# Turning the memory keys: transposes of bf16 copies in place of a second projection

**Profile.** How to read it: one execution, slowest core, us unless ns; L and a number is a source line. 1 busy time by engine, 2 the same in 40 slices (tenths; PEclk the granted TensorE clock), 3 DMA queues, 4 the chain that set the end, 5 groups by cost and what they waited for, 6 DMA issues and landing times.

```text
span 2710.4 us, 36190 instructions; the slowest of 8 cores (2673.8 to 2710.4 us)
## 1 busy us (share of the span) xinstructions
PE 2352.9 (87%) x13106; PEld 1208.0 (45%) x13266; DVE 751.7 (28%) x1452; ACT 614.3 (23%) x896; POOL 53.7 (2%) x104
## 2 busy tenths in 40 slices
PE   3879987858998799978999789796599999999998
PEld 2544544423443344433454334342266666666543
DVE  2322022200124422253223522335112121221233
ACT  2322234401133221332222321233111111011121
POOL 0000100000000000000000000000000000000000
PEclk9889989979999899999999899997699999999999
DMA  8886874242366364654556444665444745565653
GB/s 193 196 177 157 162 138 84 57 114 82 78 183 177 120 189 133 184 159 160 156 140 173 162 148 110 200 212 163 120 122 94 180 100 128 125 141 129 148 157 138
DMA packets 72952, 392.27 MB, mean 145 GB/s; under 512 B 8888, under 2 KB 15160, under 8 KB 43070
## 3 DMA queue, kind: packets, MB, share of 16 engines
q0 software_dynamic: 15296, 136.08, 28.1%
q1 hardware_dynamic: 57486, 253.87, 27.3%
HBM read 428.80 MB, written 97.65 MB: 194 GB/s over the span
## 4 chain that ended last, share of the span: by engine, by line
PE 73%; DMA 13%; DVE 6%; issue 4%; ACT 3%; another core or an unknown queue 2%; DVEq 0%; SPq 0%; ACTq 0%; POOL 0%; POOLq 0%
PE ps L435 67%; DMA s_hpl<-hps 2%; DMA s_xt<-xm 2%; DMA s_C0f<-sC 2%; DVE s_C0f L1373 2%; PE ps L773 2%; DVE s_gbc L1358 1%; PE ps L442 1%; PE ps L779 1%; DMA Cs<-s_C0f 1%; DMA s_W<-w_out 1%; DMA s_W<-w_in 1%; DMA np_<-s_nst 1%; DMA s_xt<-xp 1%
## 5 line engine op out<-in xcount | busy, mean ns | idle before, releaser
L435 PE MATMUL ps<-s_W,s_hT 128*128 128x512 bf16 x3076 | 705.7, 384 | 34.2 <-ACT s_ea L942 17.4
L435 PE MATMUL ps<-s_hT,s_W 128*128 128x384 bf16 x3456 | 596.3, 328 | 37.7 <-DVE s_hT L1093 22.6
L435 PEld LDWEIGHTS ps<-s_W,s_hT 128*128 128x128 bf16 x3168 | 306.3, 99 | 400.9 <-issue 60.7
L435 PEld LDWEIGHTS ps<-s_hT,s_W 128*128 128x128 bf16 x3456 | 338.9, 98 | 268.8 <-issue 50.6
L435 PE MATMUL ps<-s_W,s_hpl 128*128 128x512 bf16 x997 | 262.2, 422 | 84.1 <-DMA s_hpl<-hps 80.9
L435 PE MATMUL ps<-s_yt,s_W 128*128 128x384 bf16 x1536 | 274.4, 327 | 26.6 <-DMA s_yt<-yin 26.6
L1373 DVE SCALAR_TENSOR_TENSOR s_C0f<-s_C0f,s_dsall,ps 128x512 f32<-128x512 f32 x256 | 174.2, 742 | 206.2 <-PE ps L779 156.1
L435 PEld LDWEIGHTS ps<-s_yt,s_W 128*128 128x128 bf16 x1536 | 150.6, 98 | 126.8 <-issue 28.0
L435 PEld LDWEIGHTS ps<-s_W,s_hpl 128*128 128x128 bf16 x1024 | 105.6, 106 | 224.1 <-issue 134.4
L1060 ACT ACTIVATE s_bs<-ps 128x384 bf16<-128x384 f32 x144 | 70.7, 491 | 565.2 <-PE ps L435 565.2
L1462 DVE TENSOR_TENSOR s_bt<-ps,s_bs 128x384 f32<-128x384 f32 x96 | 53.5, 557 | 315.9 <-PE ps L435 315.9
(11 more groups left out here) (225 smaller groups left out, 1431.7 us busy)
## 6 DMA issues: line engine op xcount, KB each, us to landing
s_W<-w_in POOLq DMA_DIRECT2D x40, 2048.0 KB, 17.7
s_C0f<-sC SPq DMA_DIRECT2D x64, 1024.0 KB, 5.9
Cs<-s_C0f SPq DMA_DIRECT2D x64, 1024.0 KB, 5.1
s_yt<-yin SPq DMA_DIRECT2D x24, 768.0 KB, 5.0
s_yt<-yin SPq DMA_DIRECT2D x12, 1536.0 KB, 8.6
s_hpl<-hps SPq DMA_DIRECT2D x32, 512.0 KB, 4.1
s_xt<-xm SPq DMA_DIRECT2D x9, 1024.0 KB, 13.5
s_yt<-xm SPq DMA_DIRECT2D x9, 1024.0 KB, 5.1
```

Source lines behind the costliest of these rows:

```text
L435: ins = pe.matmul(out, lhsT=lhs[n], rhs=rhs[n], start=(n == 0), stop=(n == len(lhs) - 1))
```

**Old kernel.**

| | us |
|---|---|
| median of 3 runs | 2706.43 (2704.62 to 2712.03) |
| the profiled execution, its own time | 2711.93 |
| its span, the slowest of 8 cores | 2710.4 (cores from 2673.8) |
| TensorE (PE) matmuls busy | 2352.9 (87%) |
| VectorE (DVE) busy | 751.7 (28%) |
| ScalarE (ACT) busy | 614.3 (23%) |
| the chain that ended last | PE 73%, DMA 13%, DVE 6%, issue 4%, ACT 3% |

**Task.**

```python
def mem_kv(mem, g_mem, w_mem_kv):            # mem (4, 256, 2048), w_mem_kv (2048, 2048)
    kv = rmsnorm(mem, g_mem) @ w_mem_kv
    k, v = jnp.split(kv, 2, axis=-1)         # each (256, 1024): 4 heads of 256
    return (k.reshape(B, MEM_TOKENS, MEM_HEADS, MEM_HEAD_DIM),
            v.reshape(B, MEM_TOKENS, MEM_HEADS, MEM_HEAD_DIM))

def cross_attn(q, mem_k, mem_v):
    s = jnp.einsum('blhd,bmhd->bhlm', qh, mem_k.astype(q.dtype)).astype(jnp.float32) * (MEM_HEAD_DIM ** -0.5)
    a = jax.nn.softmax(s, axis=-1).astype(q.dtype)
    o = jnp.einsum('bhlm,bmhd->blhd', a, mem_v.astype(q.dtype))
```

**Patch.** For a key block the four `kt` groups of matmuls go away. The two `kv` groups are now drained twice, by ScalarE in float32 for the store and by VectorE into bf16 rows, in the tile Vp, which holds nothing else until the values of blocks 2 and 3 arrive. New `kt` steps, one behind `norm` 12 and one behind `stats` 14, turn these rows by four 128x128 transposes for each of the two token tiles into a bank of ring q, and VectorE copies the bank to KTp. The scores wait for the last two of these copies.

```diff
--- before.py
+++ after.py
@@ -38,7 +38,7 @@
             fill += [("cq", (t - 2) // 3, dc) for dc in range(8)]
         s += fill[0:3]
         fill = fill[3:]
-    s += fill + [("kv", 0), ("kv", 1), ("norm", 12), ("stats", 14), ("kv", 2), ("gate", 0), ("kv", 3), ("norm", 13),
+    s += fill + [("kv", 0), ("kv", 1), ("norm", 12), ("kt", 0), ("stats", 14), ("kt", 1), ("kv", 2), ("gate", 0), ("kv", 3), ("norm", 13),
                  ("stats", 15), ("gate", 7), ("wscale",)]
     after = {(0, 1): [("gate", 1)], (0, 3): [("norm", 14), ("stats", 16)], (0, 5): [("gate", 2)], (0, 7): [("norm", 15), ("stats", 17)],
              (1, 0): [("gate", 3)], (1, 2): [("norm", 16), ("stats", 18)], (1, 4): [("gate", 4), ("norm", 17)], (1, 6): [("gate", 5)],
@@ -481,14 +481,16 @@
                         pe.wait_ge(*drained(("norm", 11, 1)))
                     pe.wait_ge(s_W[wslot[wk]], wcount[wk])
                     for i in range(2):
-                        b = take(("kv", cb, i), nxt("p", 4), 1 if cb < 2 else 2)
+                        b = take(("kv", cb, i), nxt("p", 4), 2)
                         group(ps[b][:], [memhT[:, k, i * 128:(i + 1) * 128] for k in range(KC)], [w[:, k, :] for k in range(KC)]).then_inc(s_full[b], 1)
                         wlast[wk] = ("kv", cb, i)
-                    if cb < 2:
-                        for dt_ in range(4):
-                            b = take(("kt", cb * 4 + dt_), nxt("p", 4))
-                            group(ps[b][:, 0:256], [w[:, k, dt_ * 128:(dt_ + 1) * 128] for k in range(KC)], [memhT[:, k, :] for k in range(KC)]).then_inc(s_full[b], 1)
-                            wlast[wk] = ("kt", cb * 4 + dt_)
+
+                def kt(cb):
+
+                    for i in range(2):
+                        pe.wait_ge(*drained(("kv", cb, i)))
+                        b = take(("kt", cb, i), nxt("q", 2, 4))
+                        flip(b, [Vp[:, cb, i * 512 + c * 128:i * 512 + (c + 1) * 128] for c in range(4)]).then_inc(s_full[b], 1)
 
                 def gate(ch):
                     if ch < 7:
@@ -561,6 +563,8 @@
                         cq(step[1], step[2])
                     elif step[0] == "kv":
                         kv(step[1])
+                    elif step[0] == "kt":
+                        kt(step[1])
                     elif step[0] == "gate":
                         gate(step[1])
                     elif step[0] == "chain":
@@ -616,8 +620,8 @@
 
                 def mix_sc(i):
                     if i == 0:
-                        for dt_ in range(4, 8):
-                            pe.wait_ge(*drained(("kt", dt_)))
+                        for n in range(2):
+                            pe.wait_ge(*drained(("kt", 1, n)))
                     for hb in range(2):
                         b = take(("sc", i, hb), nxt("p", 4))
                         for hh in range(2):
@@ -1196,14 +1200,16 @@
                                           op=ALU.mult).then_inc(s_wpg, 1)
                     elif step[0] == "kv":
                         cb = step[1]
-                        if cb >= 2:
-                            for i in range(2):
-                                dve.wait_ge(*drained_once(("kv", cb, i)))
-                                evac(("kv", cb, i), Vp[:, i, (cb - 2) * 512:(cb - 1) * 512])
-                        else:
-                            for dt_ in range(4):
-                                key = ("kt", cb * 4 + dt_)
-                                evac(key, KTp[:, cb * 4 + dt_, :], ps[bank(key)][:, 0:256])
+                        for i in range(2):
+                            dve.wait_ge(*drained_once(("kv", cb, i)))
+                            evac(("kv", cb, i), Vp[:, i, (cb - 2) * 512:(cb - 1) * 512] if cb >= 2 else Vp[:, cb, i * 512:(i + 1) * 512])
+                    elif step[0] == "kt":
+                        cb = step[1]
+                        for i in range(2):
+                            b = bank(("kt", cb, i))
+                            dve.wait_ge(*full(("kt", cb, i)))
+                            dve.tensor_copy(out=KTp[:, cb * 4:cb * 4 + 4, i * 128:(i + 1) * 128],
+                                            in_=psb[b][:, 0:512].rearrange("p (c t) -> p c t", c=4)).then_inc(s_drn[b], 1)
                     elif step[0] == "gate":
                         ch = step[1]
                         b = bank(step)
```

**Predicted.** Not TensorE alone but the landing of weights, fetched into two alternating buffers, was taken to bound this stretch. Moving transfers into the empty 11.5 us gave about 12 us: 2706.4 - 12 = 2694.5 us, range 2686 to 2704 us.

**Outcome.** New time over old: 0.9964, so close to no change.

The changed kernel takes 2703.63 us (median of all 21 runs) beside 2711.36 us of the kernel before in the same comparison; the ratio is 0.9964, with a 95% interval of 0.9951 to 0.9977: about 9.7 us faster (6.2 to 13.3). Runs in which one die ran several per cent longer at a lower clock are left out of every ratio and every mean span. The profiled execution took 2704.94 us, its span is 2703.4 us on core 1.

The account below looks back on a forecast made before the run.

Parts of the forecast that it names:

- TensorE alone does not bound the kernel here: Where the change acts, TensorE also waits for weight blocks, 9.59 and 6.29 us; its work shrinks by some 15 us.
- The fourth block's request comes some 20 us earlier: The fetch of the fourth memory block's weights, requested at 173.15 us before, should be requested some 20 us earlier.
- The pooling block's request comes some 14 us earlier: The fetch of the first pooling-value weights, requested at 180.95 us before, should be requested some 14 us earlier.
- The transfers move forward into the empty 11.5 us: Both weight transfers move into about 11.5 us of unused DMA time and no further, the engines being full around it.
- What sets the start of the pooling projections is the landing of their weights: The pooling projections start when their weights land, not when TensorE's earlier work ends; the sum is about 12 us.
- The key evacuations move to VectorE, off the path: Draining the key blocks' results moves to VectorE and was expected off the path, so no time was counted.
- The transposes cost 1.2 us: The 16 transposes added on TensorE, at 0.074 us each, were put at 1.2 us.
- From there on the whole schedule follows: After the pooling projections start, all later work moves earlier with them, as TensorE orders it; about 12 us in all.
- The earlier weight traffic delays rows and stores that share the DMA engines: Strongest way to end slower: pooling weights land no earlier, TensorE's next products run at reduced clock; about 2712 us, slower 0.06.

**Why the prediction was right.**

The prediction gave 12 us (2694.5 us, from 2706.4 us, a ratio of 0.9956) and a range of 2686 to 2704 us. Measured was a ratio of 0.9964 (0.9951 to 0.9977), about 9.7 us. Its mechanism held up to the landing of the weights. The step from there to the start of the pooling projections did not hold, so that the total came this close to 12 us is in part luck.

The main cause is the earlier request of the next weights. A weight buffer can be filled again only when the last product from it is complete. Before, the second projection of the keys held the buffer of the second key block, and the DMA engines stood nearly idle for about 11.5 us because no one could ask for the fourth block. Without it the request comes 15.0 us after the start of the memory projection and not 32.2 us (means over the cores), the idle stretch is filled, and the pooling projections start at 59.9 us where they started at 64.2 us.

Two runs show it. With the 128 matmuls put back as work that nobody reads, ahead of that request, the request came at 28.4 us, about 5 us of the idle stretch and both waits for weights returned, and the ratio was 0.9994 (0.9979 to 1.0009): the gain was lost, though the banks and the evacuations stayed those of the changed kernel. With the same 128 matmuls behind the request, TensorE did about as much work as before the change, but in time in which it had been waiting; the mean over the eight cores was 2683.3 us beside 2681.7 us of the changed kernel on the same chip and 2690.5 us of the kernel before. By the slowest core this run has 0.9979 (0.9961 to 0.9998) and the changed kernel 0.9950 (0.9933 to 0.9967), so a loss of a few us is not ruled out; a loss of the whole 14 us is. The slowest core does not tell the two places apart either, as 0.9979 and 0.9994 lie in each other's intervals. The mean over the cores does: 7.2 us under the kernel before with the work behind the request (error 1.5 us), 0.1 us above it with the work ahead (error 1.4 us). Each is compared with the kernel before on its own chip; on the chip of the run with the work ahead, the changed kernel itself was not run.

Point by point:

- TensorE alone does not bound the kernel here: right. Removing 16.7 us of matmuls gave 9.7 us, and 14.3 us of them put back in another place cost 1.6 us on the mean of the cores, within the error of 1.9 us.
- The fourth block's request comes some 20 us earlier: right for the slowest core, 153.30 us where it was 173.15 us. It is 19.7 us on the mean of the four cores that reach the memory projection last, and 14.8 us on the other four.
- The pooling block's request comes some 14 us earlier: 9.8 us, 171.12 us where it was 180.95 us. The third block's products now reached TensorE ahead of their own weights (0.83 us of waiting) and ran at the lower of the two clocks at first (granted clock 0.50 from 161 to 166 us, 1.00 from 166 to 171 us): 9.50 us for 32 of them, where 31 of them had taken 6.85 us in the kernel before.
- The transfers move forward into the empty 11.5 us: right. The first product with the fourth block came 12.6 us earlier (177.82 us where it was 190.39 us), and the pooling weights landed at 191.4 us (issued at 171.12 us, 20.3 us to landing), where TensorE had waited for them until 207.27 us.
- What sets the start of the pooling projections is the landing of their weights: this is the step that failed. On core 1 they started at 199.77 us, 8.4 us after the landing and only 7.5 us sooner than before the change (on core 4); over the cores the start moved by 7.6 us on the four late ones and 0.9 us on the others, and not by 12 us. The stores of the keys, 256 KB each, had to share the DMA engines with the fourth block's weights, landed 35.7 to 36.2 us after issue in place of 2.1 to 9.1 us, and kept their staging tiles so long that ScalarE waited 23.52 us for one, VectorE came after ScalarE on the same bank, and TensorE waited 9.34 us for the bank. This wait stood on all eight cores, 7.6 to 9.5 us.
- The key evacuations move to VectorE, off the path: no run shows them on it. The evacuations that TensorE waits for in that chain are those of the values, which VectorE did before the change too, and with staging tiles of their own for the values the wait was gone while the key evacuations stayed on VectorE.
- The transposes cost 1.2 us: they were 2.2 us busy with 4.4 us of waits around them. It cost nothing that shows, since the third block's weights had not landed.
- From there on the whole schedule follows: only in part shown. The first 16 pooling products took 3.6 us on all cores, where they had taken 5.6 us on the mean, so the band products started 6.5 us sooner. At the states' recomputation the lead was 3.9 us in this execution and 9.8 us in another of the same kernel. How a start 4.3 us sooner becomes 9.7 us in all is not shown.
- The earlier weight traffic delays rows and stores that share the DMA engines: this was the reason why it might end slower. It took place, as those stores show, but it ate a part of the gain and not all of it.

The Trainium skill, DMA: Bandwidth & Descriptors, section "Issuing engines are not separate DMA queues", says that transfers run on the same 16 DMA engines and interleave, whichever engine issued them. The trace agrees: the stores were issued from SyncE and the weights from GpSimd, and on core 1 the stores took 35.7 to 36.2 us beside the weights, and 6.4 to 8.0 us in the run in which the fourth block's request was held back until they had landed (medians of 6.3 to 14.3 us over all cores there).

With staging tiles of their own for the values, that wait was gone, and the pooling part started 50.7 us after the memory projection in place of 57.7 us on the mean of the cores. The mean over the cores' spans fell by 3.0 us (2678.7 ± 1.4 beside 2681.7 ± 1.3), but the slowest core did not gain: 0.9961 (0.9945 to 0.9976) beside 0.9950. So the wait is shown to hold up the pooling part; what it costs in the time of the kernel stays open. The lead of 6.9 us at the pooling part was 2.0 us at the states' recomputation: ahead of that, TensorE waits for a load of its own (tile s_hpl), 25.2 us in place of 23.3 us on the mean of the cores, so a part of the lead is lost there.

The run that held the request until the third block was complete is no clean proof either way. It was to put the request back to where it had been, but put it to 30.7 us and the pooling block's directly behind it, and kept 0.9975 (0.9961 to 0.9989). It fits the main cause in this: the pooling part started 30.4 us after the request there, 32.0 us after it before the change and 32.1 us with the work put back ahead of it. In the changed kernel it is 44.9 us, where the chain behind the stores holds the start up, and 36.1 us with the values' own staging tiles: the transfers behind an earlier request take longer, and it gains less than it is earlier.

**What to carry to other kernels.**

Where weights are fetched into buffers in turn, look for the last product that holds a buffer, and ask what the DMA engines do until it ends: work ahead of that release costs time, while the same work behind it can be free. When a transfer moves forward, list what else is in flight at its new place, and who waits for those to land; here a store that nobody had waited for became a wait of 9 us for TensorE. A gain of a few us in one stage is read from the mean over all cores and from more than one execution: the time of the slowest core hides it, and the start times of two executions of one kernel differed by 2.2 us on the mean here.

**What the runs showed of the hardware.**

The spread between the cores is larger than the gain. In the profiled execution of the changed kernel the stretch from the first product of the states' recomputation (tile s_hpl) to the first product with tile s_yt took 1355.6 us on core 7 (558.0 to 1913.6 us) and 1375.2 us on core 1 (562.8 to 1938.0 us). Two cores of one execution, with the same instructions, differ there by 19.6 us, nearly the whole 22.6 us between their spans (2680.8 and 2703.4 us).

A wait for weights costs more than its length. Where the pooling part began right behind a wait of 6.2 us (core 1, before the change), its first 16 products took 5.79 us; on the same core after the change, with no wait ahead of them, 3.61 us. It was so on other cores: 4.9 to 6.5 us on seven of the eight before the change, and 3.6 us on all eight after it. The line of core 1 before the change:

```profile
...
205.65 5.79 PE L435 MATMUL ps<-s_W,s_hp 128*128 128x512 bf16 x16 [6.21 <-DMA s_W<-w_in]
...
```

The views by stretches of core 1 after the change show the granted clock, as a share of 2.4 GHz (columns: us, PE, PEld, DVE, ACT, POOL busy, PEclk, DMA share, GB/s):

```profile
...
177.80:193.30 15.50, 6.21 (x16) 2.13 (x16) 0.78 (x2) 1.17 (x2) 0.00 (x0) 0.61 0.99 233
193.30:199.80 6.50, 6.44 (x49) 3.33 (x50) 1.62 (x4) 1.66 (x3) 0.53 (x1) 0.73 0.69 228
199.80:212.00 12.20, 12.20 (x76) 5.75 (x73) 5.93 (x7) 4.29 (x7) 0.00 (x0) 1.00 0.98 164
...
```

In the stretch with the 9.34 us wait the mean granted clock was 0.61, near the lower level of 1.2 GHz; in the busy stretch from 199.80 us it was 1.00. In those 5.6 us of core 1 before the change (205.65 to 211.27 us) it was 0.61 as well.
